# A hybrid decoder layer on eight cores: order of the first loads and of one weight load, keys and y turned by DMA

**Profiler page.** One profiled execution on the slowest core, in us unless ns is written; L12 is line 12 of the kernel. 1 busy time (PEld: TensorE's weight loads), 2 busy tenths in 40 slices (PEclk: granted clock), 3 DMA queues, 4 the chain that ended last, 5 costly groups with the idle time before them and its releaser, 6 DMA issues.

```text
span 890.3 us, 16667 instructions; the slowest of 8 cores (880.0 to 890.3 us)
## 1 busy us (share of the span) xinstructions
PE 856.0 (96%) x5650; PEld 513.1 (58%) x5650; DVE 539.9 (61%) x1080; ACT 398.4 (45%) x776; POOL 203.5 (23%) x312
## 2 busy tenths in 40 slices
PE   3989999999999999889999999999999999999995
PEld 2658666877677755445655555655556545455452
DVE  5858787486876884454544445755544544665566
ACT  2866567766675654351221121211122244645454
POOL 4334224425443242110010000211000011312211
PEclk9999999999999999989999999999999999999999
DMA  8995234125123079851192011682102523432322
GB/s 195 205 182 98 96 119 108 49 49 119 25 49 61 8 116 261 136 103 66 48 142 49 1 48 48 103 181 78 35 24 35 107 50 77 125 89 81 89 69 95
DMA packets 66821, 80.57 MB, mean 91 GB/s; under 512 B 43132, under 2 KB 45440, under 8 KB 65458
## 3 DMA queue, kind: packets, MB, share of 16 engines
q0 software_dynamic: 13648, 32.71, 21.9%
q1 hardware_dynamic: 53090, 46.80, 18.8%
HBM read 81.23 MB, written 18.12 MB: 112 GB/s over the span
## 4 chain that ended last, share of the span: by engine, by line
PE 86%; DMA 6%; ACT 2%; issue 2%; SPq 1%; DVE 1%; POOL 1%; POOLq 0%; ACTq 0%; DVEq 0%
PE pb L252 86%; DMA AR<-AR 3%; ACT AR L252 2%; DMA AR<-w_down 1%; SPq L276 1%; DVE AR L252 1%; DMA AR<-w_u 1%; DMA AR<-xp 1%; POOL SMALL L252 1%; ACT L252 0%; POOLq L283 0%; DVE SMALL L252 0%; ACTq L235 0%; DVEq L235 0%; SPq L235 0%
## 5 line engine op out<-in xcount | busy, mean ns | idle before, releaser
L252 PE MATMUL pb<-AR 128*128 128x512 bf16 (+6 forms) x5280 | 842.2, 320 | 10.2 <-DVE AR L252 6.5
L252 PEld LDWEIGHTS pb<-AR 128*128 128x128 bf16 (+2 forms) x5280 | 488.9, 99 | 343.9 <-issue 24.5
L252 ACT ACTIVATE AR<-pb 128x384 f32<-128x384 f32 (+4 forms) x356 | 171.8, 494 | 372.5 <-PE pb L252 306.5
L252 DVE TENSOR_TENSOR AR<-AR,pb 128x512 f32<-128x512 f32 (+3 forms) x226 | 132.6, 591 | 122.6 <-PE pb L252 122.0
L252 DVE TENSOR_TENSOR AR<-AR 128x384 bf16<-128x384 f32 (+7 forms) x257 | 136.0, 533 | 109.4 <-ACT AR L252 100.7
L252 ACT ACTIVATE AR<-AR 128x1024 bf16<-128x1024 f32 (+7 forms) x178 | 114.2, 674 | 65.4 <-DVE AR L252 35.3
L252 POOL TENSOR_TENSOR SMALL<-SMALL,NEGH 128x1 f32<-128x1 f32 (+1 forms) x102 | 70.1, 691 | 43.2 <-DVE SMALL L252 33.2
L252 POOL TENSOR_SCALAR SMALL<-SMALL 128x1 f32<-128x1 f32 x84 | 25.3, 301 | 236.8 <-ACT AR L252 206.7
L252 ACT ACTIVATE AR<-AR,SMALL 128x1024 bf16<-128x1024 f32 (+1 forms) x61 | 63.1, 1043 | 28.9 <-POOL SMALL L252 20.2
L252 DVE TENSOR_TENSOR AR<-pb,AR 128x258 f32<-128x258 f32 (+3 forms) x86 | 47.6, 580 | 17.2 <-PE pb L252 14.3
L252 POOL TENSOR_TENSOR AR<-AR 128x512 bf16<-128x512 f32 (+2 forms) x37 | 44.6, 1210 | 53.8 <-ACT AR L252 48.7
(11 more groups left out here) (72 smaller groups left out, 198.5 us busy)
## 6 DMA issues: line engine op xcount, KB each, us to landing
AR<-w_up POOLq DMA_DIRECT2D x8, 1024.0 KB, 11.1
AR<-w_down POOLq DMA_DIRECT2D x8, 1024.0 KB, 11.4
y_p<-AR SPq DMA_DIRECT2D x15, 512.0 KB, 2.6
hscr<-AR SPq DMA_DIRECT2D x8, 512.0 KB, 3.9
AR<-xp SPq DMA_DIRECT2D x4, 1024.0 KB, 5.2
AR<-hscr SPq DMA_DIRECT2D x8, 512.0 KB, 6.9
AR<-sC SPq DMA_DIRECT2D x8, 512.0 KB, 4.9
o_Cs<-AR SPq DMA_DIRECT2D x8, 512.0 KB, 3.5
```

Of the source, the lines that this page charges most:

```text
L252: ins = getattr(e, name)(**kw)
```

**Starting point.**

- time, median of 3 runs: 892.16 us (890.17 to 940.5)
- profiled execution, its own time: 891.83 us
- its span (slowest core): 890.3 us (cores 880.0 to 890.3)
- TensorE matmul / weight load busy: 856.0 us (96%) / 513.1 us (58%)
- VectorE / ScalarE / GpSimd busy: 539.9 / 398.4 / 203.5 us
- chain of waits that ended last: TensorE 86%, DMA 6%, ScalarE 2%, issue 2%
- DMA: 80.57 MB, mean 91 GB/s

**Computes.**

```python
def _layer(h, pe, state, ...):
    a = rmsnorm(h, norm_mix)
    z = a @ w_in                                # 1024 -> 3080
    u, vg, q, k, vm, o, zi, zf = jnp.split(z, SPLITS, axis=-1)
    u = jax.nn.gelu(u)
    vg = layernorm(jax.nn.gelu(vg), gm_ln_g, gm_ln_b)
    y_gm = _gmlp_mix(u, vg, gm_ws, gm_bs, gm_len)          # causal 128x128 mixing per head
    ig = (zi + ml_b_i).astype(jnp.float32)
    lf = jax.nn.log_sigmoid((zf + ml_b_f).astype(jnp.float32))
    hm, state = _mlstm(q, k, vm, ig, lf, state, ml_len)    # 4 heads, chunks of 128
    hm = rmsnorm(hm.reshape(B, T, ML_HEADS, ML_HEAD_DIM), ml_norm.reshape(ML_HEADS, ML_HEAD_DIM))
    y_ml = jax.nn.sigmoid(o) * hm.reshape(B, T, ML_WIDTH).astype(o.dtype)
    h = h + jnp.concatenate([y_gm, y_ml], axis=-1) @ w_out
    f = rmsnorm(h, norm_ffn) @ w_up                        # 1024 -> 4096
    h = h + jnp.square(jax.nn.relu(f)) @ w_down
    gate = jax.nn.sigmoid(rmsnorm(h, norm_ple) @ w_ple_gate)
    h = h + gate * (pe @ w_ple_proj)
    return h, state, vg
```

**Change tried.** w_u's two halves are issued behind an early memset instead of behind the first x tile. The two first pairs are normalised one after the other, and the other first loads (constants, v, x of the third and fourth pair, m, o, q, k) stand behind the last norm of the second pair, in another order. The weights of the second FFN quarter are issued behind the last residual norm, instead of behind the reloads of h. In all groups but the first, the keys of each tile (for the state update) and y (for the output projection) are turned by a DMA transpose in SBUF instead of four matmuls against the identity into PSUM; KT's layout is changed for that. The table MOVES is another one (left out below).

```diff
@@ -864,7 +863,8 @@
         AT[0] = A.bf(8 * 256, k8(8))
         UT[3] = A.bf(4 * 256, h4)
         UT[0] = A.bf(4 * 256, h4)
-        SGT, QT, KT = [[A.bf(4 * 256, h4) for _ in range(2)] for _ in range(3)]
+        SGT, QT = [[A.bf(4 * 256, h4) for _ in range(2)] for _ in range(2)]
+        KT = [A.bf(4 * 256, ("p (j h t) -> p h j t", dict(j=2, h=4))) for _ in range(2)]
         VAUG = [A.bf(4 * 130, h4)[:, :, 0:129] for _ in range(4)]
         BIG = [A.f32(512, h4) for _ in range(2)]
         STB = [A.bf(512, h4) for _ in range(2)]
@@ -954,8 +954,8 @@
                 for j in range(2):
                     r.append(dma(AR[:, o_ + DM * j:o_ + DM * (j + 1)], xp[t["i"] // 2][:, DM * j:DM * (j + 1)], eng,
                                  after=af))
-                if grp is GROUPS[0]:
-                    r[0].rate = 650e3
+                for q in r:
+                    q.rate = 300e3 if q is r[0] and grp is GROUPS[0] else 230e3
                 return r
             dma(AR[:, o_:o_ + DM * len(grp)], xs if t["ty"] else xp[t["i"] // 2], eng, after=af)
 
@@ -980,8 +980,6 @@
         x0 = load_x(GROUPS[0], one=True)
         dma(CPK[:, 0:192], cpk[:, 0:192])
         load_x(GROUPS[1], one=True)
-        for hp in range(2):
-            dma(WU2[hp].rearrange("p k n -> p (k n)"), w_u2[hp], eng="pool", after=x0[:1])
         act(SMALL[:, 0, 0:1], ONEB[:, 0:1], AF.Square)
         P.warm = cp("dve", IDB[:], IDF).idx
         memset("dve", BSR, 0.0)
@@ -990,7 +988,10 @@
         memset("dve", SELB[:, 3:9], 1.0)
         memset("dve", ONEF, 1.0)
         for b_ in (ROWX + R3 + DCB):
-            memset("dve", b_, 0.0)
+            q = memset("dve", b_, 0.0)
+            if b_ is R3[0]:
+                for hp in range(2):
+                    dma(WU2[hp].rearrange("p k n -> p (k n)"), w_u2[hp], eng="pool", after=[q])
         memset("dve", ZROW[:], 0.0)
         memset("dve", EPSC[:], EPS)
         memset("dve", NEGH[:], -0.5)
@@ -1113,7 +1114,8 @@
             for j, t in enumerate(grp):
                 cp("act", vaug(t)[:, :, 0:128], tokm("m", at, j).rearrange("p (h d) -> p h d", h=4))
             feat("q", at, n, lambda p, hs: cp("act", QT[d2][:, hs, 0:n], p))
-            feat("k", at, n, lambda p, hs: act(KT[d2][:, hs, 0:n], p, AF.Copy, scale=QK_SCALE))
+            feat("k", at, n, lambda p, hs: act(KT[d2][:, hs, 0:n // 128, :], p.rearrange("p h (j t) -> p h j t", t=128),
+                                               AF.Copy, scale=QK_SCALE))
             return pg
 
         def stage_G(gi, pg):
@@ -1246,19 +1248,23 @@
                 tk = slice(j * 128, (j + 1) * 128)
                 wint, emt, wend = ex[:, j, 0, :], ex[:, j, 1, :], ex[:, j, 2, :]
                 big = BIG[n % 2]
-                va, kt, qt = vaug(t), KT[d2], QT[d2]
+                va, kt, qt = vaug(t), KT[d2][:, :, j, :], QT[d2]
                 ktok = KTOK[n % 2] if ty == 0 else KTOKS[:]
-                pk = psb("M")
-                trs([(pk[:, h * 128:(h + 1) * 128], kt[:, h, tk], IDB[:]) for h in range(4)])
-                tt("dve", ktok, pk[:, 0:512].rearrange("p (h d) -> p h d", h=4),
-                   wend.unsqueeze(2).to_broadcast([128, 4, 128]), ALU.mult)
+                if gi:
+                    dma(ktok, kt.rearrange("p h t -> p (h t)"), transpose=True)
+                    ksrc = ktok
+                else:
+                    pk = psb("M")
+                    trs([(pk[:, h * 128:(h + 1) * 128], kt[:, h, :], IDB[:]) for h in range(4)])
+                    ksrc = pk[:, 0:512].rearrange("p (h d) -> p h d", h=4)
+                tt("dve", ktok, ksrc, wend.unsqueeze(2).to_broadcast([128, 4, 128]), ALU.mult)
                 pc = ps("M").rearrange("p (h t) -> p h t", h=4)
                 mmx([(pc[:, h, :], OH[:, h, :], r3[:, tk], True, True) for h in range(4)])
                 tt("dve", big, pc, MSK[:, ty, :].unsqueeze(1).to_broadcast([128, 4, 128]), ALU.add)
                 for h in range(4):
                     act(big[:, h, :], big[:, h, :], AF.Exp, bias=aat[:, j, h:h + 1])
                 psc = ps("M").rearrange("p (h t) -> p h t", h=4)
-                mmx([(psc[:, h, :], kt[:, h, tk], qt[:, h, tk], True, True) for h in range(4)])
+                mmx([(psc[:, h, :], kt[:, h, :], qt[:, h, tk], True, True) for h in range(4)])
                 stb = STB[n % 2]
                 tt("dve", stb, psc, big, ALU.mult)
                 num, qcs = NUM[n % 2], QCS[n % 2] if ty == 0 else QCSS
@@ -1298,11 +1304,14 @@
                 tt("pool", rq, tq, NEGH[:, 0:4], ALU.pow)
                 yml = YML[n % 2]
                 tt("dve", yml, num[:, :, 0:128], rq.unsqueeze(2).to_broadcast([128, 4, 128]), ALU.mult)
-                py = psb("M")
-                trs([(py[:, h * 128:(h + 1) * 128], yml[:, h, :], IDB[:]) for h in range(4)])
-                yt = yml
-                stt("dve", yt, SGT[d2][:, :, tk], 1.0, py[:, 0:512].rearrange("p (h t) -> p h t", h=4),
-                    ALU.add, ALU.mult)
+                if gi:
+                    ysrc = yt = kt
+                    dma(yt, yml.rearrange("p h d -> p (h d)"), transpose=True)
+                else:
+                    py = psb("M")
+                    trs([(py[:, h * 128:(h + 1) * 128], yml[:, h, :], IDB[:]) for h in range(4)])
+                    ysrc, yt = py[:, 0:512].rearrange("p (h t) -> p h t", h=4), yml
+                stt("dve", yt, SGT[d2][:, :, tk], 1.0, ysrc, ALU.add, ALU.mult)
                 for nn in range(2):
                     cs = slice(nn * 512, (nn + 1) * 512)
                     ph = ps("M")
@@ -1420,18 +1429,21 @@
                 load_x(grp, nops[3])
             elif gi > 4:
                 load_x(grp)
-            P.tag = f"N{gi}"
-            nops[gi] = stage_N(gi)
+            for g_ in (0, 1) if gi == 0 else (gi,) if gi > 1 else ():
+                P.tag = f"N{g_}"
+                nops[g_] = stage_N(g_)
             if gi == 0:
                 P.tag = "start"
-                load_x(GROUPS[2], nops[0][1:], "pool", one=True)
-                P.tag = "V0"
-                late = [P.ops[-3]]
-                load_win("v", after=late)
+                late = nops[1][1:]
                 dma(CPK[:, 192:512], cpk[:, 192:512], eng="pool", after=late)
                 ws_load(0, BIG[0], "pool", late)
                 dma(rp, rpk[:, 0:2, :], eng="pool", after=late)
                 dma(GROW, gln[0].partition_broadcast(128), eng="pool", after=late)
+                load_win("v", after=late)
+                load_x(GROUPS[2], late, "pool", one=True)
+                load_win("m", after=late)
+                load_x(GROUPS[3], late, "pool")
+                load_win("oqk", after=late)
                 P.tag = "G0"
                 wgc = CPK[:, 448:512].rearrange("p (k c) -> p k c", k=8)
                 for c_ in (0, 4):
@@ -1441,9 +1453,7 @@
                 mix_consts(0, BIG[0], BIG[1][:, 0, :])
                 bias_rows(0, rp[:, 1, :])
             if gi == 1:
-                load_x(GROUPS[3], nops[1][:1], "pool")
-                load_win("m", after=nops[1][:1])
-                load_win("oqk", after=nops[1][1:])
+                P.tag = "start"
                 load_wout(nops[1])
             P.tag = f"U{gi}"
             stage_U(gi)
@@ -1477,7 +1487,6 @@
         P.tag = "BH"
         back_h = [dma(Hs(t), hscr[t["n"]], after=q0[3:]) for tg in TG for t in tg if not t["kept"]]
         P.tag = "BN"
-        q1 = load_q(1, back_h[-1:])
 
         def norm_B(k):
             P.tag = f"BN{k}"
@@ -1494,6 +1503,9 @@
                 ffn_group(qd, k, tg)
                 if qd == 0 and k + 2 < len(TG):
                     norm_B(k + 2)
+                if (qd, k) == (0, 3):
+                    P.tag = "BN"
+                    q1 = load_q(1, P.ops[-1:])
                 P.tag = "SU"
                 if (qd, k) == (0, 4):
                     state_load(0), state_load(1)
```

More of the change, by code:

```diff
@@ L585 @@
 MOVES = """
[L586 to L614, removed]
+B0 -360.2  B1/pe 49.6  B1 215.4  B2/pe 188.4  B2 13.4  B3/pe 19.2  B3/act -104.5  B3 40.3  C/pe 7.7  C/dve -49.9
+G0 -84.1  G1/dve 48.9  G2 12.1  G3/pe -9.5  G3 -75  G4 -32.6  G6 -41.4  G8 -17.4  M0 -1.7  M1/dve 16.3  M1 4
@@ new lines @@
+M2/dve 8.1  M2 -64.5  M3/pe 13.4  M3 8.4  M4/act -25.7  M4 60.7  M5 -207.9  M7/pe 46.9  M7/act -8.6  M7 28.6
+M8/pe 10.4  M8 40.7  N3 -47.1  P0 -52.3  P1/pe 2.4  P1 -19.6  P2/pe 13.8  P2 -22.8  P3 -19  P4/pe 20.7  P4 15.7
+P5/pe 35.6  P5 11.4  P6/pe 28.7  P6/act -24.3  P6 14.1  P7 81.3  P8/pe -6.7  P8 65.9  SU/pe -23.9  SU 301.4
+U2/pe -10  U2 -13.9  U3 80.7  U5 -25.3  U7/pe -5.4  U7 16.2  V1 11.7  V2 7.2  V3/dve 56.4  V3 45.7  V4 41.1
+V5/pe 3.6  V5/dve -8.9  V5 -12.2  V6 55.6  V7/pe 18.7  V7 -6.8  V8 72.4  #167 -1.2  #183 -27  #184 -31.4  #193 -13.4
@@ new lines @@
+#199 6  #273 6.1  #287 22.9  #288 -48.1  #302 -4.7  #310 18.6  #312 12.4  #330 4.6  #351 -3  #370 -0.5  #399 25.1
```

(20 more changed lines are left out.)

**Estimate beforehand.** TensorE was taken to bound the kernel from about 60 us to the end. The terms 6.7 + 5 + 1.5 + 2, about 15 us, led from 892 to 877 us, range 867 to 888 in 8 of 10 cases.

**Outcome.** Faster: a run takes 0.79% less time than it did.

The changed kernel takes 884.36 us (883.0 to 885.76) against 891.37 us: the ratio is 0.9921, with a 95% interval of 0.9909 to 0.9933. That is 7.0 us faster, where 15 were forecast.

A forecast was written before the change was run, and what follows sets the result against it.

The forecast's parts named there:

- Keys and y turned by DMA instead of TensorE: Tiles outside the first group: 120 TensorE transposes of 128x128 become 30 DMA transposes, removing about 6.7 us.
- The second quarter's weights behind the norms: At 380.70 us: with these weights issued after the norms, TensorE's gap mostly closes, 5 us; full clock returns 1.5 us.
- The start: At the first U matmuls, which waited 3.06 us for w_u: issuing w_u earlier gains perhaps 2 us.
- the later loads: The reordered loads after w_u: claimed to be worth nothing sure, no gain counted.
- a third of the turns' 96 us of landing: Sync queue, before output matmuls: 32 us unhidden against 15 gained, 909 us; slower by over 2%: 0.04.

**Why the prediction was right in two steps and wrong in the third.**

The kernel got 7.0 us faster (891.37 to 884.36 us), inside the forecast range of 867 to 888 us and within 2% as thought likeliest, but the forecast was 15 us, the sum of three steps. Two came true and gave a little more than forecast; the third was wrong by some 11 us, and that the time still fell into the range is owed to the range's width. The main cause of what was measured: two gains of about 8 us each, and about 9 us lost in the first 100 us. There the change issues the loads of the constants, v, m, o, q, k and x of the third and fourth pair (the held loads) only behind the last norm of the second pair, which left the DMA channel half idle (58 and 85 GB/s at 16 to 24 us, where it moved 183 and 315).

- **Keys and y turned by DMA instead of TensorE, forecast 6.7 us: right.** With 120 dummy matmuls of 128x128 put back on TensorE, in the place of the turns taken off it, the changed kernel took 892.04 us, 7.7 us more. The 30 DMA turns land in 3.1 us, and in the trace of the changed kernel neither VectorE nor ScalarE nor TensorE waits for a DMA transpose at all (before, VectorE waited 20.2 us and ScalarE 17.2 us for those of the norms). By the Trainium skill's page "VectorE: DVE Perf Modes" (The three transpose paths, and Rules for kernel authors) a 128x128 bf16 transpose takes 390 ns on TensorE and 1309 ns by DMA, and TensorE is to be used where PSUM will do. The measurement decides otherwise here: each took 0.064 us of a full TensorE (7.7/120), and the DMA's latency cost nothing that shows.
- **The second quarter's weights behind the norms, forecast 5 + 1.5 us: right, a little small.** Put into the kernel before, with the state loads that had waited for those weights set free, this gave 8.3 us (890.91 to 882.6 us). The norms' DMA transposes landed in 3.1 us instead of 8.8, the 5.8 us gap on TensorE closed, and the clock behind it stayed whole. The Trainium skill's page "DMA: Bandwidth & Descriptors" (Issuing engines are not separate DMA queues) says that DMAs started by ScalarE, the sync engine or GpSimd run on the same 16 DMA engines and interleave; the trace agrees, since loads issued by GpSimd stretched transposes issued by the sync engine from 3.1 to 8.8 us.
- **The start, forecast as 2 us gained from w_u (the weights of the first U matmuls) and the later loads "worth nothing sure": wrong, and this is the step that failed.** The prediction put the reordered later loads at nothing without a reason; held back, they cost about half of what the start lost, as the next point shows. By the other two terms the start lost 7.7 + 8.3 - 7.0 = 9.0 us, if the two gains add up and give or take 2 us by the intervals, and at 100 us TensorE was about 10 us of matmuls behind. w_u, issued 2 us sooner, took 12.9 us to land instead of 10.9 beside the x tiles, and the first U matmul began at 16.83 us (before: 16.46): no gain. The other loads went out at 20.6 us, when the x tiles and w_u had landed, so the channel ran at a share of 0.31 and 0.61 at 16 to 24 us, where it had been full (1.05 and 1.04); by 70 us it had brought 12.30 MB instead of 13.57. At the 194 GB/s of the kernel before 1.27 MB is 6.5 us. v's weights landed later, and TensorE's matmuls on them began at 35.62 us instead of 30.83. The page before could have told: its DMA row reads 8, 9, 9 in the first three slices of 22 us, and a stretch that the channel fills cannot lose transfer time for nothing.
- **How far that is shown.** With the held loads released about 5 us sooner and the engines' orders kept, the changed kernel took 880.63 us, 3.7 us less; with the fillers alone cut as in that run it took 884.89 us, no less. The same hold put into the kernel before, orders kept, cost 5.3 us (3.8 to 7.0). By an estimate from the DMA shares, a stretch's length times the share that is missing against the kernel before, the hole in the channel shrank from 4.7 to 1.3 us at 16 to 24 us in the first of these runs, 3.4 us for 3.7 us gained, and was 5.8 us at 20 to 28 us in the last (shares of 0.26 and 0.38 against 1.04 and 1.06), for 5.3 us lost: about one us for each us of hole. So the hold is shown to cost some 4 to 5 of the 9 us.
- **What stays open.** The cause of the other 4 to 5 us was not isolated. The trace says where they are: at 60 to 100 us TensorE was busy 35.80 of 40 us (before: 40.00), standing 2.35 and 1.86 us for ScalarE at 76 to 81 us, and with the loads released sooner still only 35.54. ScalarE had stood 7.68 us in its order for the sample tile's x (landing in 13.8 us instead of 8.2; 8.91 us of standing with the loads released sooner), with evictions queued behind it. With the same hold in the kernel before, in the old orders, ScalarE waited 0.6 us for that x and TensorE was busy 38.94 of the 40 us. So this part takes more than the hold: the changed kernel's new order of work, or of the loads among themselves, comes into question, and neither was tested.

The way in which the forecast feared to end slower, a third of the turns' 96 us of landing (32 us) unhidden, did not come: no wait of that kind shows.

**What to carry to other kernels.**

Before holding a load back, look at the channel's share in the stretches behind the old release: where it was full, as here, a us of hole came back as about a us of time. A load that competes with DMA transposes on which the critical path waits, and that is itself needed long after, is the one to hold back; then see what is chained behind it, for the state loads chained behind such weights turned 8.3 us of gain into 5 us of loss. Take filler work out of an engine's busy time before calling it full, and on an engine that is full, price an operation at the time by which it delays the next (here 0.06 us), not at its latency.

**What the runs showed of the hardware that was not expected.**

DMA transposes are sensitive to other traffic: the same ten residual-norm transposes (128x1024, bf16) landed in a median of 8.8 us beside streaming weights and 3.1 us without. Two 512 KB loads issued 2 us sooner beside four x loads landed hardly sooner, and the x loads later: 10.9 us became 12.9 us for them, and 7.5 became 10.4 us for the x tiles. And a wait of VectorE for one late load, 13.15 us, passed on 11.38 us to TensorE, in a stretch (400 to 450 us) where TensorE was busy 50.00 of 50 us in the kernel before. The same weight loads beside the norms cost the cores differently: in one execution of the kernel before TensorE idled 6 us at 340 to 400 us on two of them and about 2 us on four others.
